# Reordering around three matrix joints and two norms of a two-block transformer kernel

### What is the reference?

```python
# first block: after attention and convolution
y_att = attend(q, k, v) @ w_attn_o                       # 1024 x 1024
merged = sigmoid(ga) * y_att + sigmoid(gc) * y_conv
x = x + g1 * (merged @ w_out)                            # 1024 x 1024
...
# second block, layer 0 (dense) and the norm that opens layer 1
x = layernorm(ALPHA * x + (1 + g1) * mix, ln1_g, ln1_b)
u = x * (1 + sc2) + sh2
ff = (silu(u @ w_gate) * (u @ w_up)) @ w_down            # 1024 -> 2816 -> 1024
x = layernorm(ALPHA * x + (1 + g2) * ff, ln2_g, ln2_b)
u = x * (1 + sc1) + sh1                                  # layer 1, then its mixer
```

### What was edited?

Five things are done. In `mix_out`, the first two slabs of `w_out` are multiplied as a pair: chunks 0 to 6 of both, then chunk 7 of both, after a wait that both slabs are split; and ScalarE rounds the source before it starts the first four row fetches. In `dense_up`, ScalarE rounds the first half slab of `w_down` (`down_first`, laid over the tile of `crow`) before the last slab's eviction, and TensorE does its 11 products with the high part of the hidden state at the end of the block. `dense_down` then goes on with the low part of the hidden state; VectorE, not GpSimd, makes that slab's low part; the condition row is loaded once that slab has been used. A square root of one value is put behind the Silu there. In the two norms the first two slabs are rounded behind the squares, and the fold of gain and bias is made behind centring.

```diff
@@ norm_act
             act.activation(self.squares[:, k, :], self.x[:, k, :], ACT.Square).then_inc(squared.sem, 1)
+        for i in range(2):
+            self.round_slab(act, s, base, i)
         self.inverse_act(act, eps)
@@ norm_dve
+        for k in range(KT):
+            dve.scalar_tensor_tensor(self.x[:, k, :], ...).then_inc(centred.sem, 1)
         dve.tensor_tensor(s.fold[:, 0, :], gain, scale, ALU.mult).then_inc(folded.sem, 1)
         ...
-        for k in range(KT):
-            dve.scalar_tensor_tensor(self.x[:, k, :], ...).then_inc(centred.sem, 1)
@@ mix_out, tensor
-                for i in range(KT):
+                pair = [(base + KT + i) % SLOTS for i in range(2)]
+                pe.wait_ge(self.taken, base + KT - SLOTS + 2)
+                pe.wait_ge(slab_split.sem, slab_split.at(KT + 2))
+                for chunks in (range(KT - 1), range(KT - 1, KT)):
+                    for slot in pair:
+                        for k in chunks:
+                            pe.wait_ge(split.sem, split.at(KT + k + 1))
+                            at = slice(k * P, (k + 1) * P)
+                            for n, (w, x) in enumerate(((s.high, s.mhigh), (s.low, s.mhigh), (s.high, s.mlow))):
+                                mm = pe.matmul(self.bank[:, slot, :], w[:, slot % 2, at], x[:, k, :], ...)
+                        if KT - 1 in chunks:
+                            mm.then_inc(self.slab_used, 1)
+                for i in range(2, KT):
@@ mix_out, scalar
+                self.round_source(act, s, s.o)
                 for n in range(ROW_SLOTS):
                     self.fetch_row(act, s, self.d["ada"], columns, n)
-                self.round_source(act, s, s.o)
@@ mix_in and dense_up, scalar
-                for i in range(2):
-                    self.round_slab(act, s, base, i)
                 self.norm_act(act, s, LN_EPS, ...)
@@ dense_up, tensor
                 self.slabs(pe, SLOTS, N - SLOTS, self.fine(pe, s, SLOTS, ready=None))
+                pe.wait_ge(self.taken, base + N - SLOTS + 1)
+                pe.wait_ge(done.sem, done.at(HALF_FT))
+                pe.wait_ge(downed.sem, downed.at(1))
+                for k in range(HALF_FT):
+                    pe.matmul(self.bank[:, 0, :], s.down_first[:, k * P:(k + 1) * P], s.hidden[0][:, k, :], start=k == 0, stop=False)
@@ dense_up, scalar
+                def round_down():
+                    pos = base + N
+                    act.wait_ge(self.landed[pos % SLOTS], 16 * (pos // SLOTS + 1))
+                    act.wait_ge(self.slab_used, base + SLOTS)
+                    act.activation(s.down_first[:], self.ring[pos % SLOTS][:, 0:HALF_FT * P], ACT.Copy).then_inc(downed.sem, 1)
...
+                    if i == N - 1:
+                        round_down()
@@ dense_down, sync
+                sp.wait_ge(self.slab_used, base + 1)
                 sp.dma_start(self.crow[:, 1, :], self.d["cond"][:, 2, :]).then_inc(second.sem, 16)
@@ dense_down, tensor
                     if i == 0:
-                        pe.wait_ge(rounded.sem, rounded.at(1))
                         for k in range(HALF_FT):
-                            at = slice(k * P, (k + 1) * P)
-                            for n, x in enumerate((s.hidden[0][:, k, :], s.hidden[1][k])):
-                                pe.matmul(self.bank[:, 0, :], s.high[:, 0, at], x, start=k == 0 and n == 0, stop=False)
-                        pe.wait_ge(split.sem, split.at(1))
+                            pe.matmul(self.bank[:, 0, :], s.down_first[:, k * P:(k + 1) * P], s.hidden[1][k], start=False, stop=False)
+                        pe.wait_ge(first_low.sem, first_low.at(1))
@@ dense_down, gpsimd: slabs 1 to 15 only
@@ dense_down, scalar
-                for i in range(2):
-                    round_slab(i)
+                round_slab(1)
                 for n in range(ROW_SLOTS):
                     self.fetch_row(act, s, self.d["ada"], columns, n)
-                act.wait_ge(second.sem, second.at(16))
-                act.activation(self.crow[:, 1, :], self.crow[:, 1, :], ACT.Silu).then_inc(ready.sem, 1)
                 for i in range(2, N):
                     round_slab(i)
+                    if i == 2:
+                        act.wait_ge(second.sem, second.at(16))
+                        act.activation(self.crow[:, 1, :], self.crow[:, 1, :], ACT.Silu).then_inc(ready.sem, 1)
+                        act.activation(self.one_root, self.eps[EPS], ACT.Sqrt)
@@ dense_down, vector
+                dve.tensor_tensor(s.low[:, 0, :], self.ring[base % SLOTS][:, 0:WIDTH], s.down_first[:].bitcast(F32), ALU.subtract).then_inc(first_low.sem, 1)
                 dve.wait_ge(ready.sem, ready.at(1))
```

More of the change, by code:

```diff
@@ L444, in norm_dve @@
         normed, rounded, split, folded = (self.sig(n) for n in ("normed", "h_rounded", "h_split", "folded"))
+        for k in range(KT):
+            dve.scalar_tensor_tensor(self.x[:, k, :], self.side[:, 1, :], -1.0 / D, self.x[:, k, :], ALU.mult, ALU.add).then_inc(centred.sem, 1)
         dve.tensor_tensor(s.fold[:, 0, :], gain, scale, ALU.mult).then_inc(folded.sem, 1)
@@ L448, in norm_dve @@
         dve.tensor_tensor(s.fold[:, 1, :], s.fold[:, 1, :], shift, ALU.add).then_inc(folded.sem, 1)
-        for k in range(KT):
-            dve.scalar_tensor_tensor(self.x[:, k, :], self.side[:, 1, :], -1.0 / D, self.x[:, k, :], ALU.mult, ALU.add).then_inc(centred.sem, 1)
         self.inverse_dve(dve)
@@ L1254, in square_sum @@
                     return pe.matmul(self.side[:, 0, :], self.const("ones"), self.squares[:, k, :], start=k == 0, stop=k == KT - 1)
-                for i in range(KT):
+                pair = [(base + KT + i) % SLOTS for i in range(2)]
[7 more added lines that the diff above has]
+                            for n, (w, x) in enumerate(((s.high, s.mhigh), (s.low, s.mhigh), (s.high, s.mlow))):
+                                mm = pe.matmul(self.bank[:, slot, :], w[:, slot % 2, at], x[:, k, :], start=k == 0 and n == 0, stop=k == KT - 1 and n == 2)
+                        if KT - 1 in chunks:
+                            mm.then_inc(self.slab_used, 1)
+                for i in range(2, KT):
                     pos = base + KT + i
                     pe.wait_ge(self.taken, pos - SLOTS + 1)
-                    self.fine(pe, s, KT, source=(s.mhigh, s.mlow), ready=None if i else KT)(pos % SLOTS, i).then_inc(self.slab_used, 1)
+                    self.fine(pe, s, KT, source=(s.mhigh, s.mlow), ready=None)(pos % SLOTS, i).then_inc(self.slab_used, 1)
                     if i >= 2:
@@ L2540, in dense_up @@
         made, halved, done = self.sig("hidden_made"), self.sig("hidden_rounded"), self.sig("hidden_split")
+        downed = self.sig("second_cond")
         N = 2 * FT
@@ L2591, in dense_up @@
             signal.close(FT)
+        downed.close(1)
         self.close_split(N)
@@ L2602, in dense_down @@
         second, ready = self.sig("second_cond"), self.sig("cond_ready")
+        first_low = self.sig("hidden_split")
         x_summed, averaged = self.sig("x_summed"), self.sig("averaged")
@@ L2613, in _ @@
                     half = i % 2
-                    pe.wait_ge(self.taken, base + i - SLOTS + 1)
                     if i == 0:
-                        pe.wait_ge(rounded.sem, rounded.at(1))
                         for k in range(HALF_FT):
-                            at = slice(k * P, (k + 1) * P)
-                            for n, x in enumerate((s.hidden[0][:, k, :], s.hidden[1][k])):
-                                pe.matmul(self.bank[:, 0, :], s.high[:, 0, at], x, start=k == 0 and n == 0, stop=False)
-                        pe.wait_ge(split.sem, split.at(1))
+                            pe.matmul(self.bank[:, 0, :], s.down_first[:, k * P:(k + 1) * P], s.hidden[1][k], start=False, stop=False)
+                        pe.wait_ge(first_low.sem, first_low.at(1))
                         for k in range(HALF_FT):
@@ L2625, in _ @@
                         continue
-                    pe.wait_ge(split.sem, split.at(i + 1))
+                    pe.wait_ge(self.taken, base + i - SLOTS + 1)
+                    pe.wait_ge(split.sem, split.at(i))
                     for k in range(HALF_FT):
@@ L2636, in _ @@
             def _(pool):
-                for i in range(N):
-                    pool.wait_ge(rounded.sem, rounded.at(i + 1))
+                for i in range(1, N):
+                    pool.wait_ge(rounded.sem, rounded.at(i))
                     pool.tensor_tensor(s.low[:, i % 2, :], self.ring[(base + i) % SLOTS][:, 0:WIDTH], s.high[:, i % 2, :].bitcast(F32),
@@ L2687, in dense_down @@
         averaged.close(1)
-        rounded.close(N)
-        split.close(N)
+        rounded.close(N - 1)
+        split.close(N - 1)
+        first_low.close(1)
         self.used += N
@@ L3900, in build @@
                             s.third = (third[:, 0, :], third[:, 1, :])
+                            s.down_first = self.over("down_first", self.crow, [P, HALF_FT * P])
```

### What does the profiler show before the change?

The page is one execution under the profiler, slowest core; times in us unless marked ns, Lnnn a source line. Parts: engine busy times, 40 slices in busy tenths (PEclk is TensorE's granted clock), DMA queues, the critical chain, the costliest instruction groups (busy, mean ns, idle before and its releaser), DMA issues. The chain is left out here.

```text
span 4145.6 us, 42433 instructions
## 1 busy us (share of the span) xinstructions
PE 3763.9 (91%) x14816; PEld 2508.7 (61%) x14816; DVE 2716.0 (66%) x4486; ACT 1555.1 (38%) x2475; POOL 1023.4 (25%) x764
## 2 busy tenths in 40 slices
PE   8998989887777787788999999998999999999998
PEld 6886566332323333334678877867884857667885
DVE  3894667876766766777554467358644536566987
ACT  2454433222322322322244323446432324334775
POOL 0792032333333333333123443410000000000000
PEclk9998999999999999999999999999999999999999
DMA  4561068999999999999723365308859578796995
GB/s 182 172 182 56 26 220 310 399 420 415 416 416 415 416 414 419 414 416 416 290 90 91 97 225 192 93 29 353 320 184 401 218 290 349 267 387 229 380 379 205
DMA packets 189583, 1160.04 MB, mean 280 GB/s; under 512 B 20944, under 2 KB 20944, under 8 KB 76496
## 3 DMA queue, kind: packets, MB, share of 16 engines
q1 hardware_dynamic: 89232, 521.18, 33.9%
q0 software_dynamic: 76896, 548.44, 32.2%
q10 hardware_dynamic: 23264, 88.02, 5.9%
HBM read 1143.40 MB, written 14.16 MB: 279 GB/s over the span
## 5 line engine op out<-in xcount | busy, mean ns | idle before, releaser
L1895 PE MATMUL psum<-row,diag 128*128 128x512 f32 x1432 | 689.2, 626 | 201.1 <-ACT diag L1732 200.7
L1578 DVE CUSTOM_DVE_ANT_0 row<-row,psum 128x1024 f32<-128x1024 f32 x410 | 499.4, 1218 | 268.7 <-DMA row<-in_peer_uv,expert 268.0
L1895 PEld LDWEIGHTS psum<-row,diag 128*128 128x128 f32 x1432 | 270.5, 197 | 593.2 <-ACT diag L1732 304.2
L1557 POOL DMA_INDIRECT row<-in_peer_uv,expert x410 | 389.4, 950 | 714.4 <-DMA row<-in_peer_uv,expert 409.8
L3147 PE MATMUL psum<-exp_high,exp_xt 128*128 128x512 f32 x1056 | 420.5, 398 | 6.0 <-DVE exp_begun L3508 2.5
L1732 ACT ACTIVATE diag<-consts_sb,coef 128x128 f32<-128x128 f32 x446 | 157.9, 395 | 592.0 <-DVE coef L1586 589.7
L3147 PE MATMUL psum<-exp_high,exp_xlow 128*128 128x512 f32 x880 | 344.1, 391 | 0.0
L3104 POOL COPY exp_number<-moe_slot_token 128x1 uint32<-128x1 uint32 x14 | 4.6, 329 | 1059.1 <-PE psum L3123 1007.3
L3147 PEld LDWEIGHTS psum<-exp_high,exp_xt 128*128 128x128 f32 x1056 | 198.8, 188 | 50.2 <-issue 2.8
L1788 ACT ACTIVATE acts<-acts 128x2 f32<-128x2 f32 x255 | 51.3, 201 | 366.9 <-DVE acts L1578 366.9
L3178 PE MATMUL psum<-exp_high,exp_ht 128*128 128x512 f32 x480 | 187.7, 391 | 0.8 <-DVE exp_htlow L3463 0.8
(11 more groups left out here) (795 smaller groups left out, 8646.4 us busy)
## 6 DMA issues: line engine op xcount, KB each, us to landing
exp_wring_more<-in_moe SPq DMA_DIRECT2D x77, 1024.0 KB, 6.1
slab_ring<-in_w_in SPq DMA_DIRECT2D x116, 512.0 KB, 3.9
slab_ring<-in_moe SPq DMA_DIRECT2D x52, 1024.0 KB, 6.4
exp_wring<-in_moe SPq DMA_DIRECT2D x52, 1024.0 KB, 7.7
h<-in_moe SPq DMA_DIRECT2D x52, 1024.0 KB, 6.5
x<-in_moe SPq DMA_DIRECT2D x52, 1024.0 KB, 5.8
squares<-in_moe SPq DMA_DIRECT2D x52, 1024.0 KB, 6.0
exp_wring_last<-in_moe SPq DMA_DIRECT2D x26, 1024.0 KB, 6.8
```

The lines of the kernel that those rows point to most:

```text
L1557: pool.indirect_dma_start(out=s.pair[row % PAIRS], out_offset=None, in_=d["peer_uv"], in_offset=bass.IndirectOffsetOnAxis(ap=s.expert[:, g ...
L1578: dve.tensor_tensor_reduce(at, at, tokens[g // PH], 1.0, 0.0, ALU.mult, ALU.add, s.act[:, g % 2, j:j + 1]).then_inc(row_used.sem, 1)
L1895: mm = pe.matmul(sums[:, half * T:(half + 1) * T], s.diag[:, number[g, j] % DIAGS, :], v_part(g, j)[:, half * T:(half + 1) * T], start=fir ...
```

### What were the times without the change?

| | before |
|---|---|
| median of three runs | 4145.96 us |
| the profiled execution's own time | 4147.42 us |
| its span | 4145.6 us |
| TensorE busy (matmul) | 3763.9 us, 91% |
| VectorE, ScalarE, GpSimd busy | 2716.0, 1555.1, 1023.4 us |
| mean granted TensorE clock | 0.974 |
| `mix_out`, first slab product starts at | 554.9 us |
| `dense_up`, slab products | 2178.1 to 2418.4 us |
| `dense_down`, slab products | 2423.0 to 2545.6 us |

### Did it help?

The kernel needs nearly the same time, 0.41% more.

The changed kernel takes 4165.66 us, median of 13 runs (4160.69 to 4171.34); the kernel before, measured beside it, 4154.19 us (4136.19 to 4159.27). The ratio is 1.0041 with a 95% interval of 1.0032 to 1.0050: about 17 us slower. The profiled execution has a span of 4169.2 us (4145.6 before), at a mean granted TensorE clock of 0.968 (0.974).

What follows compares the result with a forecast made beforehand. TensorE was taken to bound all stages touched, so only its waits and slow stretches could change: dense joint minus 6.5, norms minus 1.4, mixing joint plus 7.1, about minus 1 us, giving 4145 us, range 4137 to 4154.

Steps and rivals of the forecast that it cites:

- 1.4 us off for the two norms: Norms: squares follow VectorE instead of beginning after centring's first chunk, 0.7 us earlier in each, minus 1.4 us.
- may eat some of it: Norms: GpSimd's subtractions now run beside VectorE's small copies and may eat some of the 1.4 us gain; no size given.
- minus 0.7: Each norm: squares follow VectorE and come 0.7 us earlier.
- Minus 6.5 us: Dense joint: 11 of 33 matmuls run before the block ends, slab 1's low part comes in time; minus 6.5 us.
- waits 3 us for slab 10: Mixing joint: both buffers held to the pair's end, so slab 10 is rounded and split with TensorE idle, about 3 us.
- plus 7.1 us: Mixing joint: pair waits for both splits until 604.8, then slow pace and slab 10's wait; slab 10 starts 7.1 us later.
- held it to VectorE's pace as it was: Mixing joint: the second split ends at 604.8 us, paced by VectorE's rows and not by TensorE, free at about 598.
- its strongest other way: Mixing joint: earlier start carries VectorE's chain, pair starts near 603 without slow stretch; costs only 3 us, kernel 4141 us.
- the sum, minus 1 us: Whole kernel: minus 6.5, minus 1.4 and plus 7.1 make about minus 1 us, 4145 us, no change.

### Why the kernel got slower, and where the prediction was wrong

**The main cause is the norms.** The change rounds the first two weight slabs behind the squares instead of ahead of them, so that GpSimd's subtractions for these slabs, with the third slab's right behind them (2.3 us each, three in a row), fall on the moment when VectorE scales the identity by the inverse roots. Those four operations took 0.88 us in the kernel before and 4.96 us in the changed one, in both norms, with TensorE waiting for them. TensorE then ran at half its clock (granted 0.50 in 2188.4 to 2192.3 us, 1.00 at the same place before), and the ten short products on constants that stand ahead of the first slab's products took 4.38 us instead of 2.32. Together that is 6.1 us from the start of the scalings to the first slab product of a norm (9.98 against 3.92). With this part of the change alone the kernel took 4157.59 us against 4148.03 (ratio 1.0024, 1.0014 to 1.0033), 10 of the 17 us by the ratios. With the scalings on ScalarE and the subtractions left in place, each of the two norms was 5.6 to 5.7 us shorter than in the changed kernel. Put together, the three parts run singly (1.0024, 1.0013 and 1.0003) give 1.0040; the whole has 1.0041.

The Trainium skill, page "SBUF — State Buffer", section "Who interferes with whom", says that VectorE and GpSimd share one pair of ports, that a `tensor_scalar` can be in a mode that takes it, and that the loser "fully blocks". The changed kernel's trace agrees: TensorE got the first scaled tile 0.1 us behind the end of one subtraction and the next 0.1 us behind the end of the following one.

The prediction took 1.4 us off for the two norms, because the squares start earlier, and added that the subtractions beside VectorE's small copies "may eat some of it". **This is the step that failed.** The start was seen rightly: from the beginning of the stage's work on VectorE to its copy of the sums it is 6.67 us in the changed kernel (2173.34 to 2180.01) and was 7.28 us (2164.53 to 2171.81), 0.6 us earlier. But the prediction left the collision as a remark without a price. A price lay near: in the kernel before a sum of two SBUF tiles on VectorE that usually took 0.69 us took 2.77 us beside a subtraction, and a dot product of 1.22 us took 3.31. No scaling of one SBUF tile lay beside a subtraction there, so that it would be held too had to be guessed. In the changed kernel two of the four were held, one behind the other, each for nearly the 2.3 us of a subtraction: 4.1 us. With the 2.0 us of TensorE's half clock behind it, and the 0.6 us of the earlier start off, that is plus 5.5 us a norm in place of minus 0.7.

**The dense joint was sized rightly where it was looked at, and given back behind it.** Minus 6.5 us was forecast between the last up product and the second slab, and 6.7 us was measured. But the first half slab now lies over the tile of the condition row, so that row is loaded later and VectorE's dot products start 14.8 us after the last up product (9.0 before), while TensorE is 6.7 us ahead. At the end of the stage TensorE waits 5.1 us for VectorE's last chunk of x. With this joint alone the kernel took 4150.26 us against 4148.50 (ratio 1.0003, 0.9993 to 1.0012). With the condition row in its own tile that wait fell to 0.3 us, and the way from the last up product to the next mixer to 143.8 us from 152.8. The prediction has no term for what else was on VectorE in this stage.

**The mixing joint was right in kind and near in size.** Forecast: TensorE waits for both slabs' low parts, then runs slowly, then waits 3 us for slab 10; plus 7.1 us. Measured: a wait of 4.8 us, the matmuls at half the clock for 4 us behind it, 3.1 us for slab 10, and 5.5 us from attention's end to the stage's end in the changed kernel. With this joint alone the kernel took 4155.97 us against 4148.03 (ratio 1.0013, 1.0003 to 1.0023). The pair of slabs started at 601.2 and not at 604.8 us (51.6 and 54.7 us behind the last product of attention). The forecast had held it to VectorE's pace as it was; its strongest other way, that the earlier start of the stage carries this chain along, came true in that half. The start came 1.8 us earlier, and with a wait of 2.4 us in place of 4.2 the half clock behind it (granted 0.51 for 3.4 us before, 1.00 after) was gone as well: 15 matmuls in the first 3.4 us where there had been 8, some 1.6 us more. The prediction has no term for that. The slow stretch behind the pair's own wait came all the same.

So the sum, minus 1 us, should have been: the dense joint minus 6.7 and plus 7.8 (3.4 and 4.4, given back in the kernel with that joint alone), the two norms plus 11.1 (5.6 and 5.5, in the kernel with them alone), the mixing joint plus 5.4 (0.0013 of 4148.03): 17.6 us slower, against the 17 of the ratio. That it fits so closely is in part luck: the stretches are read from one trace each and move by up to 3 us, and by the medians the mixing joint alone is 7.9 us. No kernel with all the mends in it was run.

### What carries over to other kernels?

Before moving work to "idle" time of one engine, ask which engine it sets off, and lay that one's new interval over whatever is short and critical on VectorE. Price a VectorE operation from SBUF to SBUF beside a GpSimd subtraction at the rest of the subtraction, not at its own length (here up to 2.38 us in place of 0.28), and one more behind it at the next subtraction. Then look at what TensorE does behind the longer wait: it may run at half its clock, and here that added half as much again (2.0 us to 4.1). A joint that TensorE passes earlier is only won if the slowest helper of the next stage starts earlier too: check the last wait of that stage, and every tile that the gain borrowed.

### What did the runs show of the hardware?

In these traces every VectorE operation that GpSimd was seen to hold read its tiles from SBUF alone. In the changed kernel the scaling of a 128 x 128 SBUF tile took between 273 and 2378 ns, by one row of the trace:

```profile
L517 DVE TENSOR_SCALAR stat<-consts_sb,norm_small x16: 273/280/2378, 344.4 to 2809.0; 128x128 f32<-128x128 f32 x16
```

Centring, which reads one operand from PSUM, was not held at all: eight operations in 4.87 us beside the subtractions before, 4.88 us without them after. The same operation (SCALAR_TENSOR_TENSOR) with both operands in SBUF, usually 0.69 us, took 2.92 us in the kernel before, inside a GpSimd subtraction that ran from 2457.42 to 2460.97:

```profile
2458.59 2.92 DVE L2675 SCALAR_TENSOR_TENSOR x<-x,stat 128x512 f32<-128x512 f32 x1
```

ScalarE wasn't held either: with the scalings moved to it, four took 1.28 us in the middle of the subtractions.

TensorE's granted clock after the wait of the pair of slabs, in the changed kernel (window, us, TensorE's busy time and count, granted clock, DMA share, GB/s):

```profile
601.20:605.20 4.00, 4.00 (x10) 0.50 0.87 331
605.20:612.00 6.80, 6.80 (x31) 0.99 0.00 2
```

A wait of 4.8 us was followed by 4 us at 1.2 GHz, 10 matmuls where 17 or 18 would have run at the later pace; then 2.4 GHz again. Behind a wait of 2.4 us at the start of the same stage the clock stayed at 1.00.
